# Two queues for the expert weights: ScalarE issues the down matrices, SyncE the gate and up matrices

### What is the reference?

```python
D_MODEL, EXPERT_FF, N_EXPERTS, TOP_K, DEPTH = 1024, 512, 32, 2, 2

def hier_moe(x, w_rg, b_rg, w_re, b_re, w_eg, w_eu, w_ed):
    ...
    def expert_block(args):
        xblk, e = args
        hid = jax.nn.silu(xblk @ w_eg[e]) * (xblk @ w_eu[e])
        return hid @ w_ed[e]
    ...

for layer in range(DEPTH):
    ...
    x = x + y                       # the mixer's residual
    x = x + hier_moe(rmsnorm(x, norm_ffn[layer]), ...)
```

### Which lines change?

SyncE no longer issues the down matrices of experts 3 to 31 of a layer. ScalarE issues them from a DMA queue of its own: after the copy of the hidden values of expert e it waits until down e-1 has been computed, and issues the load of down e+2. The down matrices of experts 0 to 2 are issued by SyncE as before. What ScalarE waits for is what SyncE waited for.

```diff
                 def step(e, u):
                     self.load(sp, layer, e, u, before, True, (0, 1))
-                    self.load(sp, layer, e - 1, (u + 2) % 3, before, True, (2,))
 
                 self.load(sp, layer, 3, 0, before, True, (0, 1))
...
                 step(NE - 1, (NE - 1) % 3)
-                self.load(sp, layer, NE - 1, (NE - 1) % 3, before, True, (2,))
...
-            def act(self, act, before):
+            def act(self, act, layer, before):
...
+                def load_down(e, u):
+                    act.wait_ge(self.s["y_done"], self.at("y_done", e - 2, before))
+                    load_weights(act, layer, e, u, self.s, lambda i: None, (2,))
+
...
-                def three(i):
+                def three(i, more_loads=True):
                     for c in range(3):
                         e = i * 3 + (1 + c)
                         sigmoid(e)
                         copy_x(e + 1)
                         copy_hid(e)
+                        if c < 2 or more_loads:
+                            load_down(e + 2, c)
 
                 three(0)
-                with act.Fori(1, (NE - 2) // 3) as i:
+                with act.Fori(1, (NE - 2) // 3 - 1) as i:
                     three(i)
+                three((NE - 2) // 3 - 1, False)
                 sigmoid(NE - 1)
                 copy_hid(NE - 1)
```

More of the change, by code:

```diff
@@ L1944, in moe_act @@
                 nc.scalar.activation(VAL[:, 1, :, :, 0], Q["oh2"], ACT.Copy, scale=Q["m5"][:, 10, 0:1]).then_inc(RE["vals_made"], 1)
-                main_pass.act(act, 0)
-                more(act, layer, lambda b: more_pass.act(act, b))
+                main_pass.act(act, layer, 0)
+                more(act, layer, lambda b: more_pass.act(act, layer, b))
                 def square(t):
```

### What does the profiler show before the change?

The page is one execution under the profiler, slowest core; times in us unless marked ns, Lnnn a source line. Parts: engine busy times, 40 slices in busy tenths (PEclk is TensorE's granted clock), DMA queues, the critical chain, the costliest instruction groups (busy, mean ns, idle before and its releaser), DMA issues. The chain is left out here.

```text
span 1655.0 us, 20834 instructions
## 1 busy us (share of the span) xinstructions
PE 1365.5 (83%) x7894; PEld 731.2 (44%) x7894; DVE 467.7 (28%) x1002; ACT 340.0 (21%) x737; POOL 315.6 (19%) x413
## 2 busy tenths in 40 slices
PE   7999989948997777878746999895999878878771
PEld 3544555624554444444424444443555444444440
DVE  2066444340111011000017989524111101101105
ACT  3244233121110000000013555441111000000002
POOL 1110020101221111111103888001112111111100
PEclk9999868878999999999987999996999999999996
DMA  9710020469999999999986202334999999999994
GB/s 272 219 43 1 11 41 13 55 260 425 425 425 425 425 427 428 426 427 426 426 327 202 113 0 104 108 128 190 376 424 424 427 428 426 426 425 428 425 398 171
DMA packets 75620, 477.83 MB, mean 289 GB/s; under 512 B 25602, under 2 KB 29730, under 8 KB 50952
## 3 DMA queue, kind: packets, MB, share of 16 engines
q1 hardware_dynamic: 62504, 452.41, 66.7%
q0 software_dynamic: 13056, 24.62, 5.4%
HBM read 467.24 MB, written 28.27 MB: 299 GB/s over the span
## 5 line engine op out<-in xcount | busy, mean ns | idle before, releaser
L1630 PE MATMUL psum<-ring,arena 128*64 128x256 f32 x4096 | 493.3, 393 | 85.3 <-DMA ring<-in_w_expert_up 44.1
L1630 PEld LDWEIGHTS psum<-ring,arena 128*64 128x64 f32 x4096 | 289.7, 136 | 270.0 <-DMA ring<-in_w_expert_up 65.4
L1652 PE MATMUL psum<-ring,arena 128*64 128x512 f32 x1024 | 233.8, 597 | 58.2 <-issue 56.6
L1755 POOL COPY arena<-arena 128x1 int32 (+1 forms) x122 | 23.1, 190 | 780.9 <-DVE arena L1733 630.5
L1652 PEld LDWEIGHTS psum<-ring,arena 128*64 128x64 f32 x1024 | 77.3, 136 | 169.9 <-issue 165.9
L1733 DVE COPY arena<-psum 128x512 f32<-128x512 f32 x64 | 44.3, 692 | 301.9 <-PE psum L1652 301.9
L2212 PE MATMUL psum<-arena,ring 128*128 128x512 f32 x256 | 115.7, 603 | 1.5 <-PEq L121 1.5
L1724 DVE TENSOR_TENSOR arena<-psum,arena 128x256 f32<-128x256 f32 x64 | 27.2, 425 | 316.0 <-ACT arena L1696 316.0
L2170 POOL TENSOR_TENSOR ring<-ring 128x512 f32<-128x512 f32 x82 | 104.3, 1273 | 19.8 <-ACT ring L2372 9.1
L1690 ACT ACTIVATE arena<-psum 128x512 f32<-128x512 f32 x64 | 38.2, 597 | 318.1 <-PE psum L1617 318.1
L2492 DVE SCALAR_TENSOR_TENSOR psum<-arena,psum 128x512 f32<-128x512 f32 x129 | 97.4, 755 | 7.3 <-PE psum L2226 3.1
(11 more groups left out here) (425 smaller groups left out, 1213.8 us busy)
## 6 DMA issues: line engine op xcount, KB each, us to landing
ring<-in_w_expert_gate SPq DMA_DIRECT2D x64, 2048.0 KB, 42.4
ring<-in_w_expert_up SPq DMA_DIRECT2D x64, 2048.0 KB, 42.5
ring<-in_w_expert_down SPq DMA_DIRECT2D x64, 2048.0 KB, 42.6
ring<-in_w_in_mix SPq DMA_DIRECT2D x4, 2048.0 KB, 33.6
ring<-in_w_pw SPq DMA_DIRECT2D x4, 2048.0 KB, 26.4
ring<-y_rows SPq DMA_DIRECT2D x16, 512.0 KB, 8.1
ring<-in_w_out_mix SPq DMA_DIRECT2D x1, 4096.0 KB, 16.6
ring<-in_w_pw SPq DMA_DIRECT2D x1, 4096.0 KB, 13.5
```

Source lines behind the costliest of these rows:

```text
L1630: last = nc.tensor.matmul(P[q * CAP:(q + 1) * CAP, bank, 0:HF].rearrange("s (a b) -> s a b", b=2), Q["xt"][:, c, h, :], w[:, h, c, :].rear ...
L1652: last = nc.tensor.matmul(P[q * CAP:(q + 1) * CAP, 4, :], Q["hidt"][:, c, h, :], ring(u)[2][:, h, c, q * HB:(q + 1) * HB], start=(h == 0 a ...
```

### How long did it take before?

| | before |
|---|---|
| median of three runs | 1655.68 us |
| the profiled execution's own time | 1656.81 us |
| its span in the profile | 1655.0 us |
| TensorE (PE) busy | 1365.5 us, 83% |
| VectorE (DVE) busy | 467.7 us, 28% |
| ScalarE (ACT) busy | 340.0 us, 21% |
| hardware DMA queue q1 | 452.41 MB, 66.7% of 16 engines |
| software DMA queue q0 | 24.62 MB, 5.4% of 16 engines |
| mean DMA rate over the span | 289 GB/s |

### Did it help?

New time over old: 1.0094, so slower.

The kernel after the change takes 1667.78 us (median of five runs, 1665.66 to 1670.54), against 1652.23 us for the kernel before (median of five). The ratio is 1.0094, with a 95% interval of 1.0077 to 1.0110: slower by 12.7 to 18.2 us.

What follows compares the result with a forecast made beforehand. The prediction took weight loading to bound the kernel where the change acts (DMA share 1.01, 426 GB/s). It added 9.8 us in layer 1 and some 8 in layer 0: 1655.7 + 18 = 1673 us, between 1655 and 1680.

Steps and rivals of the forecast that it cites:

- the terms of the forecast: Tails of both layers' experts: +9.8 us in layer 1 and some +8 us in layer 0, together 18 us.
- The loading of the weights bounds the experts, and a second queue adds no rate: Experts of both layers: DMA share 1.01 at 426 GB/s, 4.9 us per matrix whoever issues it; no byte is removed.
- The two queues are served in turn, so a down lands in two matrix times, 9.8 us: Down loads on ScalarE's queue: a down, alone there, alternates with SyncE's queue and lands in about 9.8 us.
- Up 31 lands 9.8 us later, and the chain from it to the last down is fixed and costs 10.4 us: Layer 1's end: up 31 lands last, 9.8 us later; up 31, down 30, turn of hidden, 10.4 us, stand bare.
- The time between the layers gives back some 2 us in layer 0, as the convolution's weights compete less with the last scatter: After layer 0's experts: convolution weights compete less long with the last scatter and its rows, leaving some +8 us there.
- Only the tail moves: End of each layer's experts: the last expert byte lands when it did; only which matrix lands last changes.

### Why was the prediction right?

The forecast was 1673 us, slower by 18 us; measured were 1667.78 us, slower by 15.5 us (12.7 to 18.2). The main cause is the one forecast. The stream of weights is as long as ever, but with a queue of its own each down matrix overtakes the gate and up matrices, so that up 31 (the up matrix of expert 31, the last one) and not down 31 lands last in each layer, and the TensorE work behind up 31 stands bare. The last matrix lands 461.2 and 453.6 us after the layer's first weight issue (462.2 and 454.5 before), the last down's matmuls start 8.2 us after that in place of at once. A single queue in which only the last four loads were put in the order gate 31, down 30, down 31, up 31 was slower by 1.03%; with down 30 and 31 put back behind up 31, and everything else as after the change, the loss shrank from 0.94% to 0.27%. That the total came so close is in part luck: the terms of the forecast, 9.8 us for layer 1 and 8 us for layer 0, measured 7.4 and 4.2 us in the traces.

Step by step:

- *The loading of the weights bounds the experts, and a second queue adds no rate.* Right: a DMA share of 1.01 and 426 GB/s before and after, over 420 and 310 us. The Trainium skill has this in "DMA: Bandwidth & Descriptors", section "Issuing engines are not separate DMA queues": transfers from several issuing engines run on the same 16 DMA engines and interleave, and only issue time is saved. The trace agrees with that.
- *The two queues are served in turn, so a down lands in two matrix times, 9.8 us.* Right for the transfer, too short for the landing. The packet records of the kernel after have 128 packets of 16 KB for each down; from the first one's start to the last one's end it is 10.0 us (median of 58), and some 115 packets of that size start on SyncE's queue meanwhile. But the first starts 3.5 us after the issue, and the landing shows 1 us after the last, so from issue to landing it is 14.5 us (median), against 42.6 with one queue. The same page of the Trainium skill, section "Queues, rings and completion order", says that each DMA engine goes round-robin over the queues that have work; 128 packets beside 115 agree with it.
- *Up 31 lands 9.8 us later, and the chain from it to the last down is fixed and costs 10.4 us.* The first half is right: up 31 lands 9.5 us later in layer 1 and 9.2 us in layer 0, counted from the first weight issue. The chain was mis-sized. Between the two stood a wait for down 30: before the change its matmuls started at 1611.41 after 1.66 us of idle time, and it had landed at 1611.3 (42.2 us after its issue at 1569.12). The chain also held a wait of under 1 us for down 31. When both are there already, it is 8.2 us (850.30 to 858.50), 2.2 us shorter in layer 1 and 1.9 in layer 0, and the loss is 7.4 and 7.3 us.
- *The time between the layers gives back some 2 us in layer 0, as the convolution's weights compete less with the last scatter.* Right, and more: from the last down's start to the first load of the scattered rows it is 8.3 us in place of 11.4, so 3.1 us, all of it between the last scatter's issue and that load (2.7 us in place of 5.8). The single queue with up 31 last (10.2 us late there) and the two queues with down 31 alone put back (5.6 us late) show 8.3 us too; in the kernels in which the last down started up to 2.7 us late, the stretch stayed at 11.3 to 11.4.
- *Only the tail moves.* Incomplete. Gate and up are late in the last experts too, and TensorE, at 12.1 us per expert, has a backlog when the stream ends. With the last two downs put back behind up 31, down 31 landed last and no later than before, but its matmuls still started 2.7 and 3.2 us later in the two layers, in layer 1 after three experts that waited for nothing; with the old order from down 21 on, both were gone and the ratio was 1.0000 (0.9985 to 1.0016).

By the two traces the experts account for 7.3 - 3.1 + 7.4 = 11.6 us, less 0.7 us in the scatter of layer 1, so 10.9 us. The two executions traced took 1656.81 and 1667.78 us, 11.0 us apart, so they hold no more than that; the one before is 4.6 us above the median of its kernel. The timed runs say 12.7 to 18.2. What the rest is stays open; the start of the experts alone differed by up to 7 us between traces of kernels that are the same up to there, so single traces can't tell.

### What carries over to other kernels?

Where a stream of loads is bound by bandwidth and has a backlog, as here, a second queue does not make it faster, it reorders it: what goes into the queue with less ahead of it lands early, and something else lands last. Ask which load lands last and how much work hangs behind it; here the right last load was the one whose result was needed last, and one load of each layer put behind the last two cost 1% of the kernel. If a second queue is wanted for other reasons, give the last of its loads back to the first queue in the order of use. Here two of 29 were too few, and eleven were enough; numbers between were not tried.

### What did the runs show that was not expected?

The DMA engines do not stop together. Windows of the kernel before (stretch, length, busy us by engine, clock, DMA share, GB/s):

```profile
1598.00:1604.00 6.00, 5.19 (x38) 3.03 (x36) 0.69 (x1) 0.38 (x1) 1.18 (x2) 1.00 1.00 425
1604.00:1610.00 6.00, 4.76 (x41) 2.50 (x36) 0.55 (x2) 0.38 (x1) 0.00 (x0) 1.00 0.85 356
1610.00:1616.00 6.00, 4.09 (x18) 1.58 (x18) 0.99 (x2) 0.38 (x1) 0.04 (x1) 1.00 0.40 167
```

and of the kernel after

```profile
1600.00:1606.00 6.00, 4.73 (x38) 2.48 (x34) 1.12 (x2) 0.77 (x2) 1.22 (x2) 1.00 1.02 426
1606.00:1612.00 6.00, 4.97 (x30) 2.87 (x32) 0.00 (x0) 0.00 (x0) 0.00 (x0) 0.72 0.95 403
1612.00:1618.00 6.00, 6.00 (x34) 2.55 (x32) 1.11 (x2) 0.98 (x2) 0.19 (x1) 1.00 0.66 278
```

Over the last 12 us or so the share falls bit by bit, to 0.40 in the last 6 us before the last matrix lands at 1616.29. By the packet records some 16 packets are in flight at a time up to 1603 us, 13 at 1608, 8 at 1612 and 2 at 1615, while one packet takes 0.61 us all the time: some engines have long run out of work while others still bring their part of it. A matrix has landed when the slowest of them is done, so the landing of the last one is not the total of bytes over the full rate.

TensorE's granted clock fell in the experts from 0.99 and 1.00 to 0.94 and 0.93 with two queues, and it was 0.97 with two queues up to expert 20. The matmuls of gate and up took 418 ns each in place of 393 (mean), as TensorE now waits longer at one matrix and then runs on without a pause: the slow groups stand behind such waits (5.44 us in place of 3.84 behind 3.87 us of idling at 1578.72), though not every wait has one behind it (3.84 us behind 3.60 us of idling at 837.27). Where the next matrix is waited for anyway, this costs nothing: the kernel at 0.97 had the time of the kernel before. Where no wait follows, it is lost: 2.5 us behind the last wait of layer 1 with a single queue and up 31 last, and 1.8 us with two queues and the last two downs put back. A gather of token rows took 12.7 us from issue to landing in place of 9.1 (median), but TensorE's waits for gathers came to 16.5 us in all, in place of 16.6, so this cost nothing that shows.
